# Modulation chunks spread over seven stages, compression weights begun in two parts, root and copies a slot later

## The diff under test

Chunks of the modulation are dealt out anew. Of layer 0, chunks 14 to 19 stay in the compression stage and 20 to 23 go to its output projection. Of layer 1, chunks 0 to 19 are folded in the first feed-forward stage and 20 to 23 in the layer's own head projection. Of layer 2, chunks 0 and 1 are folded in the second output projection, 2 to 19 in the second feed-forward stage and 20 to 23 in the delta gates' stage, for one vector. The sums of layer 0's last gate (columns 10 and 11 of 512) move from the output projection into the first feed-forward stage. In the compression stage four folds instead of seven stand ahead of the key copies, one behind them, one where the exponentials are awaited, and none at the end. The second half of the compression's weights is requested at the start of the compression stage instead of in the stage ahead. In `project_heads` the root, reciprocal and scaled copies of a chunk come one slot later, with four buffers of sums instead of two; the last chunk's are caught up in the same slot.

```diff
--- before.py
+++ after.py
@@ -768,12 +768,12 @@
...
             ends[at] = group
-        most = max(heads)
+        most, final = max(heads), len(heads) - 1
         widest = max(n for _, _, n, _ in groups)
...
         sq = st.sb("sq", [P, TT, most * HEAD])
-        ss = st.sb("ss", [P, 2, TT, most])
+        ss = st.sb("ss", [P, 4, TT, most])
         gains = st.sb("gains", [P, len(known), HEAD])
...
@@ -848,15 +848,15 @@
...
                 dve.wait_ge(squared, j + 1)
-                if j >= 2:
-                    dve.wait_ge(placed, j - 1)
-                s = ss[:, j % 2, :, 0:n]
+                if j >= 4:
+                    dve.wait_ge(placed, j - 3)
+                s = ss[:, j % 4, :, 0:n]
                 dve.tensor_reduce(s, in_heads(sq[:, :, 0:n * HEAD], n), AX.X, ALU.add).then_inc(summed, 1)
...
             def factor(j):
-                s = ss[:, j % 2, :, 0:heads[j]]
+                s = ss[:, j % 4, :, 0:heads[j]]
                 dve.wait_ge(root_ready, j + 1)
...
@@ -888,10 +888,12 @@
...
                     mean(j - 1)
-                if j - 2 in ends:
-                    rotate(j - 2)
-                if 1 <= j <= len(heads):
-                    factor(j - 1)
+                if j - 3 in ends and j - 3 != final:
+                    rotate(j - 3)
+                if 0 <= j - 2 <= final:
+                    factor(j - 2)
+                if j - 2 == final:
+                    rotate(final)
                 if len(heads) <= j < len(chunks):
...
@@ -928,7 +930,7 @@
...
                         last = act.activation(z[:, t, col + h * HEAD:col + (h + 1) * HEAD], in_banks(j)[:, t, cols],
-                                              ACT.Copy, scale=ss[:, j % 2, t, h:h + 1])
+                                              ACT.Copy, scale=ss[:, j % 4, t, h:h + 1])
                 kept = heads[j] * HEAD
...
@@ -940,17 +942,19 @@
...
                     square(j - 1)
-                if 2 <= j <= len(heads) + 1:
-                    place(j - 2)
-                if 1 <= j <= len(heads):
-                    root(j - 1)
+                if 0 <= j - 3 < final:
+                    place(j - 3)
+                if 0 <= j - 2 <= final:
+                    root(j - 2)
+                if j - 2 == final:
+                    place(final)
                 if len(heads) <= j < len(chunks):
...
 
-def compress(nc, k, z, q_t, pc_t, vc, gates, small, w1, w1_loaded, ada):
+def compress(nc, k, z, q_t, pc_t, vc, gates, small, w1, w1_loaded, w1_rest, ada):
 
...
@@ -981,6 +985,8 @@
...
         def _(sp):
+            for to, of, arrived in w1_rest:
+                sp.dma_start(to, of).then_inc(arrived, 16)
             for half in halves[:2]:
...
@@ -1075,12 +1081,13 @@
...
                                           ALU.add).then_inc(blk_ready, 1)
-            fold(0, 7)
+            fold(0, 4)
             dve.wait_ge(small, 1)
...
             dve.tensor_copy(vc[:].rearrange("n g d -> n (g d)"), pv[0:NCMP, 0:G * HEAD]).then_inc(kv_ready, 1)
+            fold(4, 5)
             dve.wait_ge(scored, 1)
...
@@ -1090,7 +1097,7 @@
...
             dve.tensor_tensor(sc[:], sc[:], mx[:].unsqueeze(3).broadcast_to(wide), ALU.subtract).then_inc(shifted, 1)
-            fold(7, 8)
+            fold(5, 6)
             dve.wait_ge(exped, 1)
...
@@ -1101,7 +1108,6 @@
...
                                 pt[quarter % 2][0:NCMP, :]).then_inc(p_half, 1)
-            fold(8, len(halves))
 
...
@@ -1470,44 +1476,47 @@
...
                 small_loaded = sb.sem("small_loaded")
+                w1_parts = [(w1[odd * HEAD:(odd + 1) * HEAD, kv],
+                             ins["cmp_w1"][kv].rearrange("d (l o) e -> o d l e", o=2)[odd], w1_loaded[kv])
+                            for kv in range(2) for odd in range(2)]
                 turn(nc, k, "turn0", z, blocks, zt, transfers=[
                     (pos_t[0:HEAD], ins["cmp_pos"], small_loaded), (pos_t[HEAD:P], ins["cmp_pos"], small_loaded),
-                    (w2[:], ins["cmp_w2"], small_loaded)] + [
-                    (w1[odd * HEAD:(odd + 1) * HEAD, kv], ins["cmp_w1"][kv].rearrange("d (l o) e -> o d l e", o=2)[odd],
-                     w1_loaded[kv]) for kv in range(2) for odd in range(2)])
+                    (w2[:], ins["cmp_w2"], small_loaded)] + w1_parts[0:2])
                 pc_t = h_t[0:NCMP, :, :]
...
                 compress(nc, k, z, zt[:, 8:12, :], pc_t, vc, gates, (pos_t, w2, small_loaded), w1, w1_loaded,
-                         ada=((ins["ada_w0"], ins["ada_b0"]), [(c, mod, 6 * D)], 14, 24))
+                         w1_parts[2:4],
+                         ada=((ins["ada_w0"], ins["ada_b0"]), [(c, mod, 6 * D)], 14, 20))
                 sparse_attention(nc, k, z, zt, pc_t, vc, gates, o_t, (feed_out,))
             project(nc, k, "out0", o_t, chunks_out, feed_out, residual=(x, m[2]),
-                    ada=((ins["ada_w1"], ins["ada_b1"]), [(c, next_mod, 6 * D)], 0, 4), row=(mod, (4, 5, 10, 11)))
-        feed_forward(nc, k, ins, 0, m, gains[:, D:2 * D], ((ins["ada_w1"], ins["ada_b1"]), [(c, next_mod, 6 * D)], 4, 24),
-                     row=(mod, 6),
+                    ada=((ins["ada_w0"], ins["ada_b0"]), [(c, mod, 6 * D)], 20, 24), row=(mod, (4, 5)))
+        feed_forward(nc, k, ins, 0, m, gains[:, D:2 * D], ((ins["ada_w1"], ins["ada_b1"]), [(c, next_mod, 6 * D)], 0, 20),
+                     row=(mod, 6), gate_row=mod,
                      loads=[(m[0], ins["attn_norm1"].partition_broadcast(P)),
...
 
-def feed_forward(nc, k, ins, layer, m, g, ada, row=None, loads=()):
+def feed_forward(nc, k, ins, layer, m, g, ada, row=None, loads=(), gate_row=None):
 
...
         normed(nc, k, f"fnorm{layer}", k["x"], g, m[3], m[4], row=row, feeds=feeds)
-        swiglu(nc, f"ffn{layer}", k, feeds, (k["h_hi"], k["h_lo"]), k["x"][:], m[5], ada, loads)
-
-
-def swiglu(nc, name, k, feeds, h_split, x, gate, ada, loads):
+        swiglu(nc, f"ffn{layer}", k, feeds, (k["h_hi"], k["h_lo"]), k["x"][:], m[5], ada, loads, gate_row)
+
+
+def swiglu(nc, name, k, feeds, h_split, x, gate, ada, loads, row):
 
...
     first = ada[2]
-    chunks = 3 * KT - first
+    chunks = ada[3] - first
     with Stage(nc, name) as st:
+        sums = Sums(nc, k, st, row, (10, 11), 2) if row is not None else None
         u_hi, u_lo = (st.sb(n, [P, 2, 2 * D], F32R) for n in ("u_hi", "u_lo"))
...
@@ -1518,7 +1527,7 @@
...
                 "u_hi_ready", "u_split", "v_hi_ready", "v_split", "rows_ready", "acted", "weighed", "rounded",
-                "coef_ready", "down_done", "scaled", "summed"))
+                "coef_ready", "down_done", "scaled", "added"))
         beside = Modulation(nc, k, st, *ada)
...
@@ -1587,6 +1596,8 @@
...
             up(0)
+            if sums:
+                sums.sum(pe)
             for i in range(1, tiles):
...
@@ -1610,6 +1621,8 @@
...
             high_v(0)
+            if sums:
+                sums.move(act)
             for i in range(tiles):
...
@@ -1656,6 +1669,8 @@
...
             dve.wait_ge(down_done, tiles)
+            if sums:
+                dve.wait_ge(sums.moved, len(sums.jobs))
             for n in range(2 * TT):
...
@@ -1882,7 +1897,8 @@
...
                           for at in range(0, 2 * D, 2 * WIDE)]
-                project_heads(nc, k, "proj1", chunks, groups, feed, z, (*ada, 0, 2), (8, 9))
+                project_heads(nc, k, "proj1", chunks, groups, feed, z,
+                              ((ins["ada_w1"], ins["ada_b1"]), [(silu[:, 0, :], mod, 6 * D)], 20, 24), (8, 9, 10, 11))
             zt = sb.sb("zt", [P, 16, S])
...
@@ -1890,8 +1906,8 @@
...
             turn(nc, k, "oturn1", o, [i * P for i in range(KT)], h_t)
-        project(nc, k, "out1", h_t, chunks_out, feed_out, residual=(x, m[2]), ada=(*ada, 2, 4))
-    feed_forward(nc, k, ins, 1, m, next_mod[:, 2 * D:3 * D], (*ada, 4, 24),
+        project(nc, k, "out1", h_t, chunks_out, feed_out, residual=(x, m[2]), ada=(*ada, 0, 2))
+    feed_forward(nc, k, ins, 1, m, next_mod[:, 2 * D:3 * D], (*ada, 2, 20),
                  loads=[(m[0], ins["norm_g2"][0].partition_broadcast(P))])
...
@@ -1999,7 +2015,7 @@
...
 
-def delta_gates(nc, k, ins, h_t, q_t, k_tok, dg):
+def delta_gates(nc, k, ins, h_t, q_t, k_tok, dg, ada):
 
...
@@ -2035,6 +2051,7 @@
...
         turns = [(t, v) for t in range(TILES) for v in range(3 if t < TT else 2)]
+        beside = Modulation(nc, k, st, *ada)
         block = st.block()
...
@@ -2042,6 +2059,8 @@
...
             sp.dma_start(la[:], ins["dn_a_log"].partition_broadcast(P)).then_inc(loaded, 16)
+            for chunk in range(ada[2], ada[3]):
+                beside.load(sp, chunk)
 
...
@@ -2116,6 +2135,8 @@
...
                                   ).then_inc(k_summed, 1)
+            for chunk in range(ada[2], ada[2] + 2):
+                beside.fold(dve, chunk)
             dve.wait_ge(product, 1)
...
@@ -2131,6 +2152,8 @@
...
             step(dve.tensor_scalar(a[:], a[:], 0.0, None, ALU.max))
```

(5 more changed lines are left out.)

## What the kernel has to compute

```python
for i in range(DEPTH):                              # two layers, first_block
    mod = jax.nn.silu(c) @ ada_w[i] + ada_b[i]
    sh_a, sc_a, g_a, sh_f, sc_f, g_f = jnp.split(mod[:, None, :], 6, axis=-1)
    h = rms_norm(x, attn_norm[i]) * (1.0 + sc_a) + sh_a
...
    x = x + g_a * y                                 # y: sparse_mixer or diff_mixer
    h = rms_norm(x, ffn_norm[i]) * (1.0 + sc_f) + sh_f
    x = x + g_f * swiglu(h, ffn_w_gate[i], ffn_w_up[i], ffn_w_down[i])
...
def sparse_mixer(h, cos, sin, w_in, w_out, moba_qn, moba_kn, nsa_qn, nsa_kn, cmp_pos, cmp_w1, cmp_w2):
...
    kc = nsa_compress(qk_prep(kv[0, 0], nsa_kn[0], cos, sin), cmp_pos[0], cmp_w1[0], cmp_w2[0])
    vc = nsa_compress(kv[0, 1], cmp_pos[1], cmp_w1[1], cmp_w2[1])
...
mod = (silu_c @ w_ada + b_ada)                      # third layer, second_block; w_ada as above
sh1, sc1, gt1, sh2, sc2, gt2 = [mod[:, m] for m in range(6)]
hn = _modulate(_rmsnorm(h, norm_g[i, 0]), sh1, sc1)
modc = (silu_cc @ w_ada + b_ada).reshape(6, D)      # the context's, of which two rows are used
```

## The kernel as it stood

| what | value |
|---|---|
| median of 3 runs | 2335.53 us (2329.22 to 2338.27) |
| profiled execution | 2336.21 us, span 2334.4 us |
| TensorE, matmul busy | 2035.0 us, 87% of the span |
| TensorE, weight load busy | 1813.8 us, 78% |
| VectorE busy | 1646.4 us, 71% |
| ScalarE busy | 964.9 us, 41% |
| mean granted TensorE clock | 0.934 of full speed |
| mean DMA rate | 161 GB/s, 376.42 MB moved |

### One profiled run, no edit

The page is one execution under the profiler, slowest core; times in us unless marked ns, Lnnn a source line. Parts: engine busy times, 40 slices in busy tenths (PEclk is TensorE's granted clock), DMA queues, the critical chain, the costliest instruction groups (busy, mean ns, idle before and its releaser), DMA issues. The chain is left out here.

```text
span 2334.4 us, 41513 instructions
## 1 busy us (share of the span) xinstructions
PE 2035.0 (87%) x16568; PEld 1813.8 (78%) x16568; DVE 1646.4 (71%) x2761; ACT 964.9 (41%) x1503; POOL 101.4 (4%) x92
## 2 busy tenths in 40 slices
PE   8975799988579997988787878999778999999996
PEld 4873589968379985878777768999656778999996
DVE  3747788857779777773565753899996777666665
ACT  2514443335543334332444634445563334444442
POOL 1000000000000003410000200000000000000000
PEclk9967999999889998996998979999999999999998
DMA  7583488833157863320000134776005666555553
GB/s 267 207 199 111 160 307 321 295 128 127 43 220 291 305 219 113 105 91 3 2 5 3 56 116 147 226 228 214 10 0 194 218 216 228 182 194 183 189 190 135
DMA packets 163176, 376.42 MB, mean 161 GB/s; under 512 B 12586, under 2 KB 107562, under 8 KB 150954
## 3 DMA queue, kind: packets, MB, share of 16 engines
q1 hardware_dynamic: 153778, 365.50, 45.5%
q10 hardware_dynamic: 9218, 8.40, 1.0%
HBM read 362.85 MB, written 11.01 MB: 160 GB/s over the span
## 5 line engine op out<-in xcount | busy, mean ns | idle before, releaser
L1386 DVE TENSOR_TENSOR experts_v_lo<-experts_v,experts_v_hi 128x1024 fp32r<-128x1024 f32 x128 | 156.8, 1225 | 96.3 <-ACT experts_v_hi L1360 95.7
L1360 ACT CAST experts_v_hi<-experts_v 128x1024 fp32r<-128x1024 f32 x128 | 134.3, 1050 | 217.8 <-DMA experts_v<-in_peer_v 113.5
L1334 PE MATMUL experts_py<-experts_v_hi,experts_c_hi 128*128 128x512 f32 x512 | 204.0, 398 | 16.6 <-DVE experts_v_lo L1386 15.5
L1567 PE MATMUL ffn_pa<-all_h_hi,ffn_u_hi 128*128 128x256 f32 x704 | 198.6, 282 | 6.1 <-DVE ffn_u_lo L1628 6.1
L1335 PE MATMUL experts_py<-experts_v_lo,experts_c_hi 128*128 128x512 f32 x512 | 201.5, 394 | 0.0
L1569 PE MATMUL ffn_pa<-all_h_hi,ffn_u_lo 128*128 128x256 f32 x704 | 198.1, 281 | 0.0
L1568 PE MATMUL ffn_pa<-all_h_lo,ffn_u_hi 128*128 128x256 f32 x704 | 198.1, 281 | 0.0
L1338 PE MATMUL experts_py<-experts_v_hi,experts_c_lo 128*128 128x512 f32 x512 | 158.5, 391 | 0.0
L2981 PE MATMUL route_pa<-all_h_hi,route_u_hi 128*128 128x256 f32 x512 | 146.5, 286 | 8.9 <-DVE route_u_lo L2866 8.9
L1320 PE MATMUL experts_pa<-all_h_hi,experts_u_hi 128*128 128x256 f32 x512 | 144.7, 283 | 1.4 <-DVE experts_u_lo L1381 1.4
L2982 PE MATMUL route_pa<-all_h_lo,route_u_hi 128*128 128x256 f32 x512 | 145.8, 285 | 0.0
(11 more groups left out here) (582 smaller groups left out, 5762.0 us busy)
## 6 DMA issues: line engine op xcount, KB each, us to landing
experts_v<-in_peer_v SPq DMA_DIRECT2D x128, 512.0 KB, 3.4
ffnw_u<-in_ffn_columns SPq DMA_DIRECT2D x44, 1024.0 KB, 7.8
ffn_ada_w<-in_ada_w SPq DMA_DIRECT2D x40, 1024.0 KB, 5.4
route_u<-in_peer_u SPq DMA_DIRECT2D x64, 512.0 KB, 3.9
experts_u<-in_peer_u SPq DMA_DIRECT2D x64, 512.0 KB, 4.4
ffnw_v<-in_ffn_rows SPq DMA_DIRECT2D x44, 512.0 KB, 9.0
l1w_w<-in_diff_w_in SPq DMA_DIRECT2D x12, 1024.0 KB, 5.0
main_mod<-in_dn_w_qkv SPq DMA_DIRECT2D x24, 512.0 KB, 3.2
```

The costliest lines, as they stand in the source:

```text
L1334: pe.matmul(py[:, 2 * t + n, :], c_hi[:, b, part], v_hi[:, b, cols], start=start, stop=False)
L1386: dve.tensor_tensor(v_lo[:, i % 2, :], v[:, i % 2, :], v_hi[:, i % 2, :].bitcast(F32), ALU.subtract).then_inc(v_split, 1)
L1567: pe.matmul(out, u_hi[:, b, cols], h_hi[:, c, :], start=(c == 0), stop=False)
```

## Timing with the edit

The edit hardly moved the run time (-0.45%).

| | before | after |
|---|---|---|
| median, runs of both interleaved | 2340.03 us (20 runs) | 2327.64 us (20 runs) |
| ratio after / before | | 0.9955, 95% interval 0.9948 to 0.9963 |
| profiled execution's span | 2334.4 us | 2328.3 us |
| TensorE busy / VectorE busy | 2035.0 / 1646.4 us | 2037.4 / 1645.5 us |
| mean granted TensorE clock | 0.934 | 0.934 |

The kernel became 0.45% faster, about 10.5 us by the ratio (0.0045 x 2340); the two medians lie 12.4 us apart. The forecast was 17.4 us, 0.75%. The work is the same and so is the mean granted clock over the whole span; what moved are waits, and with them the places where the clock is low.

The account below looks back on a forecast made before the run. The prediction took TensorE to be held up by VectorE's work, chiefly in layer 0's compression stage. Terms -16.4 - 4 + 2 + 1 = -17.4 us took 2335.5 to 2318 us, range 2309 to 2328.

Parts of the forecast that it names:

- Root and copies a slot later: Head projections: root and copies one slot later cost nothing, as TensorE waits there for split weights, not for banks.
- Folds ahead of the key copies: Layer 0's compression stage: four folds instead of seven ahead, so the key copies start about 171.4 us, 11.7 us earlier.
- Folds behind the last copy: End of layer 0's compression stage: the last two folds, 4.79 us, disappear, saving another 4.7 us.
- Two sums fewer in layer 0's output projection: Layer 0's output projection: two sums fewer ahead of its first product, 4 us saved.
- the same two in the feed-forward stage: Feed-forward stage: it takes over the two sums from the output projection, about 2 us lost.
- Four folds in the delta gates: Delta gates: four new folds, 9.4 us, two in each gap of 7.67 and 5.92 us; 1 us lost to late weights.
- The rival that all the folds newly placed would stand exposed: Layer 1's head projection and gates: eight folds, 18.8 us, exposed, plus sums costing 3 us, give 2341 us; slower 0.04.
- The compression's weights in two requests: Compression stage: half of its weights begins a stage later, but the queue ahead stays full; nothing counted.

## Looking back

### Why the prediction was wrong

The main cause of the measured outcome: dealing the chunks out anew, above all taking four of ten modulation folds out of the compression stage, is worth about 17 us. What else was changed takes about 6.5 us of it back, and about 5 us of that is the new order in the head projections, in which root, reciprocal and scaled copies of a chunk come one slot later. With the deal of the chunks undone and the rest of the change kept, the kernel had a ratio of 1.0028 (1.0013 to 1.0043) to the kernel before; with it, 0.9955 (0.9948 to 0.9963). The kernel before with nothing but the new order had 1.0022 (1.0011 to 1.0034). The whole change measured 10.5 us where 17.4 us were forecast. The forecast's terms for the deal alone also come to 17.4 us, since it gave the rest of the change nothing.

**Root and copies a slot later, forecast nothing.** This is the step that failed. The forecast said that TensorE waits there for split weights and not for banks, so that VectorE's and ScalarE's shifted work costs nothing. The waits are indeed for the low part of the weights, but VectorE makes that part, and the shifted work stands ahead of it. In the kernel before with the new order alone, layer 1's head projection took 83.7 us against 80.5 us. Beside the 3.04 us at its start, the same in both, TensorE waited 6.85 us in it for the low parts, before 5.26 us, as a rotation of 2.7 us had moved into the slot of the first folds. The other 1.6 us are TensorE's own, busy for 75.35 us at a granted clock of 0.92 where it was 73.74 us at 0.94. That the clock follows from the waits was not tried, but all five traces with the new order have 0.92 in this stage and all three with the old one 0.94. The idle time at this stage's end is 0.7 us either way.

In layer 0 the loss is at the end of the stage. Before, VectorE's last fold ended at 125.07 us and TensorE's last product later, at 126.58 us. With the last chunk's root, factor, copies and rotation caught up in one slot, VectorE stands 1.82 us for ScalarE, and the last two folds end at 129.88 us, after TensorE's last product at 125.83 us. All engines meet at the end of a stage, so TensorE idled 4.37 us where it had idled 0.53 us. What this costs depends on the clock: with the old order back, the next stage began at 126.49 us and not at 130.20 us in one kernel. In the other, which also had the later bias request, the clock fell to 0.50 at 124 us, TensorE itself ended only at 128.91 us, and only 0.7 us came back.

**Folds ahead of the key copies, forecast 11.7 us.** Four folds instead of seven stand ahead of the copies of the compressed keys, for which TensorE waits. The mechanism was right: the copies now wait for TensorE, and TensorE's wait for the keys fell from 12.39 to 0.78 us. Against the kernel before, the size was 8.2 us (183.07 to 174.88 us); between the kernels that differ by the deal and the sums alone it was 10.7 us (185.58 to 174.88 us). The forecast took the small products ahead of the copies to end where they had ended, at 171.41 us. They ended at 174.84 us. 2.4 us of this is a later start of the compression's long products: the stage ahead ended 3 us late, the first half of the compression's weights was requested 3 us late, and the products waited 6.04 us for it. 1.0 us is the granted clock: the long products took 27.49 us at 0.50 throughout, and 26.49 us before, when the first of them ran at 1.00.

**Folds behind the last copy, forecast 4.7 us.** The two folds at the end of the compression stage are gone. Right. From the start of the key copies to the first VectorE instruction of attention the time fell from 21.0 to 16.3 us, 4.7 us.

**Two sums fewer in layer 0's output projection, forecast 4 us; the same two in the feed-forward stage, forecast 2 us lost.** Right within what the clock leaves. The output projection took 37.2 to 38.7 us in the three kernels with the old sums and 34.0 to 35.0 us in the five with the new, at granted clocks from 0.91 to 0.98. Between the kernels that differ only by the deal and the sums it went from 38.7 to 34.1 us, and the feed-forward stage grew from 194.7 to 195.8 us (before: 194.1 us).

**Four folds in the delta gates, forecast 1 us lost.** They went into the gaps of 7.67 and 5.92 us and left 3.21 and 0.65 us over; the stage grew by 0.2 us against the kernel before and by 0.9 us against the kernel without the deal (36.4 us). The rival that all the folds newly placed would stand exposed is out: the head projection of layer 1, which got four of them, became 1.9 us shorter by the deal (83.6 to 81.7 us). It had had two double folds in two slots and now has four single ones in four slots, so its folds were no more than before. The time given for this rival, 2341 us, does not follow from its terms either: 2335.5 less 20.4, plus 18.8 and 3, is 2337 us.

**What the forecast did not count: the bias rows of layer 2.** Their request moved from layer 1's head projection into its output projection. SyncE, which issues the requests, stood behind two zeroings of 1.8 us, so the 1 MB modulation chunk went out 0.9 us ahead of the third weight tile. ScalarE then waited 5.85 us for the tile, and the stage took 35.1 us where it had taken 31.4 us. With only the bias request moved behind the tile, the stage took 31.4 us again. Of the 3.6 us, the order of the requests explains about 2 us: in two more kernels with the same order of requests the stage took 33.5 and 33.6 us, at a granted clock of 0.94 to 0.95 where the changed kernel's trace had 0.89. The page "DMA: Bandwidth & Descriptors" of the Trainium skill, section "Queues, rings and completion order", says that descriptors on a DMA engine's ring are consumed in ring order. The traces agree: in the three kernels where the chunk went out just ahead of the tile, the tile landed 6.9 us after its request, and in the five others, the kernel before among them, after 4.7 to 4.8 us.

That the deal as a whole gave the forecast 17 us is in part luck: this loss and the gain of 1.9 us in layer 1's head projection were both not forecast, and they nearly cancel.

**The compression's weights in two requests, forecast nothing.** Right in sum. With all of them requested in the stage ahead the kernel had the same ratio, 0.9955 (0.9938 to 0.9971), though the compression stage began 3.6 us later. The long products started at 146.57 us there and at 145.46 us with the two requests, and half of that difference is a later end of the head projection.

**The granted clock as the cause of the shortfall.** Its mean was 0.934 in both profiled executions, and TensorE's busy time grew by 2.4 us. Within single stages it takes part, as said above, and it differs there by chance as well: one stage of the third layer that the change does not touch took 135.8 us at a clock of 0.96 in one trace and 142.6 us at 0.92 in another. So the span of one profile (6.1 us less) is a worse witness than the ratio of the runs, and the lengths of single stages are good to a few microseconds. 17 us less the 5 us of the order alone is 12 us; whether the 1.5 us to the measured 10.5 us are anything but noise was not settled.

The two repairs together, the old order and the later bias request, reached a ratio of 0.9923 (0.9896 to 0.9951, four runs), about 18 us below the kernel before.

### What to carry to other kernels

When work beside the main stream is moved and counted as free, ask what else its engine makes behind it: a wait for split weights is a wait for VectorE, and what moves ahead of the low part lengthens it. Look at the last slot of the stage too, and compare the end of each engine's list with TensorE's last product. When a producer moves earlier in time, ask what else that consumer waits for and how that wait hangs on the stage ahead; here a later start took 2.4 of 11.7 us, and a lower clock another 1.0 us. When chunks are dealt out anew, follow the small things that go with the first chunk, here a zeroing and a bias request, into the queue that they share with the weight tiles. When two traces of one edit disagree, as those with the old order do in layer 0, read the granted clock at the place before the edit is credited.

### What the runs showed of the hardware

The compression's weights came at half the rate of the modulation chunks, though both are asked for in 1 MB transfers. Each request of these weights lands in 64 partitions, each chunk in 128. The transfers after the change, in the stretches 138 to 150 us (weights) and 166 to 182 us (chunks), from the view of the DMA queues:

```profile
GB/s 181 191 195 198 232 225 205 205 195 188 191 181 184 198 188 195 184 195 181 191 236 188 222 208 201 198 188 191 188 195 184 191 188 177 205 178 198 184 191 201
DMA packets 2320, 2.34 MB, mean 195 GB/s; under 512 B 46, under 2 KB 2319, under 8 KB 2319
```

```profile
GB/s 394 366 351 238 307 361 369 361 364 402 110 23 0 125 138 128 358 381 394 384 381 307 195 79 182 366 392 381 397 374 271 8 0 0 0 0 0 0 0 0
```

195 GB/s stands against mostly 350 to 400 GB/s while a chunk is on its way. The packets are of the same size in both, about 1 KB (2.34 MB in 2320 packets here, 3.56 MB in 3514 there), so that is not the difference. The page "SBUF — State Buffer" of the Trainium skill, section "Door 1: The DMA port swizzle", says that a transfer into partitions 0 to 63 reaches half of the ports, and states 196 GB/s for 1 MB; the trace agrees. That the number of partitions is the cause here was not tried by a run of its own.

The granted clock moves between its two levels inside these stages. In the kernel before it fell to 0.50 (1.2 GHz) at about 124 us, while TensorE ran 24-column products, which took 0.37 us each there and 0.26 us at 1.00 (2.4 GHz). It was 0.50 again from 145 us on, under the compression's long products; these took 27.49 us in the changed kernel, at 0.50 throughout, and 26.49 us before, where the first of them ran at 1.00.
